# One decoder step on one core: the order of keys and values, barriers around prompt attention, the first feed-forward pair, and the sums of the first norm

### What does this kernel compute?

```python
def _rmsnorm(x, w):
    xf = x.astype(jnp.float32)
    y = xf * lax.rsqrt(jnp.mean(xf * xf, axis=-1, keepdims=True) + RMS_EPS)
    return (y * w.astype(jnp.float32)).astype(x.dtype)

def _layer(x, pos, mem_k, mem_v, ssm_init, conv_buf, ffn_buf, attend, lw):
    xn = _rmsnorm(x, lw["norm1_w"])
    z, xbc, dt_raw, q, k, v, qm, gates = _split_cols(xn @ lw["w_in"], IN_SPLITS)
    ...
    q = _partial_rope(q.reshape(b, l, ATT_HEADS, ATT_HEAD_DIM), pos)
    k = _partial_rope(k.reshape(b, l, KV_HEADS, ATT_HEAD_DIM), pos)
    v = v.reshape(b, l, KV_HEADS, ATT_HEAD_DIM)
    y_att = attend(q, k, v).reshape(b, l, ATT_WIDTH)
    ...
    h = x + merged @ lw["w_o"]
    u = _rmsnorm(h, lw["norm2_w"]) @ lw["w_up"]
    uc, ffn_new = _causal_dwconv(u, ffn_buf, lw["ffn_conv_w"], lw["ffn_conv_b"])
    ug, uv = uc[..., :D_FF], uc[..., D_FF:]
    h = h + (jax.nn.silu(ug) * uv) @ lw["w_down"]
```

### What was edited?

- Input and norm 1: the first transfer of the input holds 5 row tiles in place of 4. ScalarE makes all 8 squares (5 before). VectorE adds up six of them, and TensorE sums two single squares and that total: 15 one-column sums in place of 40. All norms now keep their partial sums in columns of their own, which VectorE adds up.
- Keys and values: the value tiles come first in the stream, then the keys; the turned values are copied while a key tile is made. The three barriers are gone; single waits stand in their place.
- Queries: both halves of the second query tile come before the first scores. The first two quarters of the first gate tile of the next stage, its own scores and its first page scores are issued between the last turns of prompt attention.
- Norm 2: ScalarE and VectorE also split each new row of h, scaled by the norm's weights but not normalised. TensorE makes the first pair out of these rows, with the sums and the spreading in between, and the result is multiplied by the factors afterwards (`act_copied`, `dve_scaled`). The second pair is the first that uses normalised rows.

```diff
+            kinds = 2 if summed else ALONE + 1
+
+            def sums_of(pe, squares, kind):
+                for c, r in enumerate(rows):
+                    mm = pe.matmul(psY[:, c * kinds + kind:c * kinds + kind + 1], squares[:, r], ones[:, 0:1], start=True, stop=True)
+                return mm
+
+            def pe_sums(pe):
                 if summed:
-                    acc, last = summed
-                    pe.wait_ge(sq_used, at["sq_used"] + KT - 1)
+                    pe.wait_ge(sq_used, at["sq_used"] + adds)
+                    sums_of(pe, acc, 0)
                     pe.wait_ge(sq_ready, at["sq_ready"] + KT)
-                    for c, r in enumerate(rows):
-                        pe.matmul(psY[:, c:c + 1], acc[:, r], ones[:, 0:1], start=True, stop=False)
-                        mm = pe.matmul(psY[:, c:c + 1], last[:, r], ones[:, 0:1], start=False, stop=True)
-                else:
-                    for k in range(KT):
-                        if k < SQ_ACT:
-                            pe.wait_ge(sq_ready, at["sq_ready"] + k + 1)
-                        else:
-                            pe.wait_ge(sq_used, at["sq_used"] + k - SQ_ACT + 1)
-                        for c, r in enumerate(rows):
-                            mm = pe.matmul(psY[:, c * KT + k:c * KT + k + 1], sq[:, k, r], ones[:, 0:1], start=True, stop=True)
-                mm.then_inc(sum_full, 1)
+                    sums_of(pe, summed[1], 1).then_inc(sum_full, 1)
+                    return
+                for k in range(ALONE):
+                    pe.wait_ge(sq_ready, at["sq_ready"] + k + 1)
+                    sums_of(pe, sq[:, k, :], k)
+                pe.wait_ge(sq_used, at["sq_used"] + adds)
+                sums_of(pe, acc, ALONE).then_inc(sum_full, 1)
...
                 if not summed:
-                    for k in range(SQ_ACT):
-                        act.wait_ge(x_in[k // (KT // 2)], 16)
+                    for k in range(KT):
+                        act.wait_ge(x_in[k // X_FIRST], 16)
                         act.activation(sq[:, k, :], src[:, k, :], ACT.Square).then_inc(sq_ready, 1)
...
+            def dve_scaled(dve, u):
+                par, k0 = slot(first_tiles, u)
+                dve.wait_ge(dense_free[par], k0 + 1)
+                dve.tensor_tensor(two(scaled[:, u, :]), two(scaled[:, u, :]), psLE[:, :, 0:HALF], ALU.mult).then_inc(t_ready, 1)
+
+            def act_copied(act, u):
+                par, k0 = slot(first_tiles, u)
+                act.wait_ge(dense_full[par], from_one(k0 + 1))
+                act.activation(two(scaled[:, u, :]), dps[:, par, :, 0:HALF], ACT.Copy).then_inc(dense_free[par], 1)
...
+                    dve.wait_ge(sq_ready, at["sq_ready"] + ALONE + 2)
+                    dve.tensor_tensor(acc[:], sq[:, ALONE, :], sq[:, ALONE + 1, :], ALU.add).then_inc(sq_used, 1)
+                    for k in range(ALONE + 2, KT):
+                        dve.wait_ge(sq_ready, at["sq_ready"] + k + 1)
+                        dve.wait_ge(sq_used, at["sq_used"] + k - ALONE - 1)
+                        dve.tensor_tensor(acc[:], acc[:], sq[:, k, :], ALU.add).then_inc(sq_used, 1)
...
                 dve.wait_ge(sum_full, at["sum"] + 1)
-                if not summed:
-                    link(dve.tensor_reduce(mean[:], psY[:, 0:(CH + 1) * KT].rearrange("p (c k) -> p c k", k=KT), AX, ALU.add))
-                dve.tensor_scalar(mean[:], psY[:, 0:CH + 1] if summed else mean[:], 1.0 / D, EPS, ALU.mult, ALU.add).then_inc(mean_ready, 1)
+                link(dve.tensor_reduce(mean[:], psY[:, 0:(CH + 1) * kinds].rearrange("p (c k) -> p c k", k=kinds), AX, ALU.add))
+                dve.tensor_scalar(mean[:], mean[:], 1.0 / D, EPS, ALU.mult, ALU.add).then_inc(mean_ready, 1)
                 dve.wait_ge(root_ready, at["root"] + 1)
                 dve.reciprocal(rs[:], rs[:]).then_inc(mean_ready, 1)
...
                 dve.wait_ge(sum_full, at["sum"] + 2)
+                if more:
+                    dve_scaled(dve, 0)
                 dst = plain if hi is None else t
                 for k in range(KT):
+                    if more and k == 4:
+                        dve_scaled(dve, 1)
...
+        X_FIRST = 5
         s0 = ExitStack()
         x_t = stage_sb(s0, "x_t", [P, KT, T])
 
         def act_load(act):
-            act.dma_start(x_t[:, 0:KT // 2, :], io["x_t"][:, 0:KT // 2, :]).then_inc(x_in[0], 16)
+            act.dma_start(x_t[:, 0:X_FIRST, :], io["x_t"][:, 0:X_FIRST, :]).then_inc(x_in[0], 16)
             act.dma_start(fea[:], io["fea"]).then_inc(fea_in, 16)
 
 
         def sp_load(sp):
             sp.dma_start(cst[:], io["cst"][:, 0:CST_A]).then_inc(cst_in, 16)
-            sp.dma_start(x_t[:, KT // 2:KT, :], io["x_t"][:, KT // 2:KT, :]).then_inc(x_in[1], 16)
+            sp.dma_start(x_t[:, X_FIRST:KT, :], io["x_t"][:, X_FIRST:KT, :]).then_inc(x_in[1], 16)
...
-                par, k0 = slot(n_kv, j)
+                par, k0 = slot(n_kv, 2 + j)
                 pe.wait_ge(dense_free[par], k0 + 1)
                 pe_rot(pe, raw, c_("rot"), rot_full)
 
+            for u in range(3):
+                pe_dense(pe, slot(n_kv, u), xn_hi, xn_lo)
             for u in range(2):
-                pe_dense(pe, slot(n_kv, u), xn_hi, xn_lo)
+                par, k0 = slot(n_kv, u)
+                pe.wait_ge(dense_free[par], k0 + 1)
             pe.wait_ge(cst_b_in, 16)
-            rotated(0)
-            pe_dense(pe, slot(n_kv, 2), xn_hi, xn_lo)
-            rotated(1)
-            pe_dense(pe, slot(n_kv, 3), xn_hi, xn_lo)
-            par, k0 = slot(n_kv, 3)
-            pe.wait_ge(dense_free[par], k0 + 1)
-
             for c in range(CH):
                 bank = psA if c < 2 else psY
                 for j in range(2):
                     mm = pe.transpose(bank[:, (c % 2) * 256 + j * P:(c % 2) * 256 + (j + 1) * P], vs[:, j, c * P:(c + 1) * P], ident)
             mm.then_inc(vt_full, 1)
+            rotated(0)
+            pe_dense(pe, slot(n_kv, 3), xn_hi, xn_lo)
             pe.wait_ge(vt_copied, 1)
             for half in range(2):
                 for j in range(2):
                     mm = pe.matmul(psA[half * TS:half * TS + TS, j * P:(j + 1) * P], vs[:, j, SEQ:T], ident, start=True, stop=True)
             mm.then_inc(vt_full, 1)
+            rotated(1)
...
                 if not last:
                     pe_project(pe, t + 1, 0)
+                if t == 0:
+                    pe_project(pe, 1, 1)
                 pe_scores_q(pe, t, 0)
                 if t:
                     pe_turns(pe, t - 1, 2)
-                if not last:
+                if t and not last:
...
+            pe.wait_ge(s_exp, (KT - 2) * CH + CH - 1)
+            pe_gate1(pe, 0, 0)
             pe_turns(pe, KT - 1, 2)
+            pe_own_scores(pe)
+            pe_gate1(pe, 0, 1)
             pe_turns(pe, KT - 1, 3)
+            pe.wait_ge(s_exp, KT * CH)
+            pe_scores(pe, 0)
...
+            dve_own(dve, link)
+            dve_scores(dve, 0)
             dve_y_q(dve, KT - 1)
-            dve.wait_ge(ylo_ready, KT)
-            dve.wait_ge(qbd_done, KT)
...
-            pe_own_scores(pe)
             for n in range(STEPS_S + 2):
                 b, c = divmod(n, CHUNKS)
-                if n < STEPS_S:
+                if 0 < n < STEPS_S:
                     pe_scores(pe, n)
                 if c == 3 and b >= 1:
                     pe_out(pe, b - 1)
-                if b < NB - 1:
+                if n >= 2 and b < NB - 1:
...
+        def act_rows(act, at):
+
+            for m in range(KT):
+                par, k0 = slot(n_wo, m)
+                act.wait_ge(dense_free[par], k0 + 1)
+                act.activation(y_hi[:, m, :], h_res[:, m, :], ACT.Identity, scale=f_("norm2", m)).then_inc(mg_hi_ready, 1)
+                act_square(act, m, at)
+
+        def dve_rows(dve, at):
+
+            for m in range(KT):
+                dve_residual_row(dve, n_wo, m)
+                dve.wait_ge(mg_hi_ready, KT + m + 1)
+                dve.scalar_tensor_tensor(y_lo[:, m, :], h_res[:, m, :], f_("norm2", m), y_hi[:, m, :].bitcast(F32),
+                                         ALU.mult, ALU.subtract).then_inc(mg_lo_ready, 1)
+                if m < KT - 1:
+                    dve_sum_square(dve, m, at)
         summed = (acc, sq2[:, 1, :])
 
 
-        norm2 = norm_stage("norm2", h_res, "norm2", xn_hi, xn_lo, summed=summed)
+        norm2 = norm_stage("norm2", h_res, "norm2", xn_hi, xn_lo, summed=summed, pooled=(2, 4), first_tiles=nstream[0])
...
-            pe_pair(pe, 0, us=(1,))
+            rows_ready = counted(mg_lo_ready, KT + 1)
+            first, second = slot(n_ffn, 0), slot(n_ffn, 1)
+            pe_dense(pe, first, y_hi, y_lo, ready=rows_ready, part=(0, KT - 1))
+            norm2.pe_sums(pe)
+            pe_dense(pe, first, y_hi, y_lo, ready=rows_ready, part=(KT - 1, KT))
+            pe_dense(pe, second, y_hi, y_lo, part=(0, 3))
+            norm2.pe_spread(pe)
```

(56 more changed lines are left out.)

126 lines of the change are left out of this document (64 added, 62 removed).

### Where does the old version spend its time?

The page is one execution under the profiler, slowest core; times in us unless marked ns, Lnnn a source line. Parts: engine busy times, 40 slices in busy tenths (PEclk is TensorE's granted clock), DMA queues, the critical chain, the costliest instruction groups (busy, mean ns, idle before and its releaser), DMA issues.

```text
span 1854.3 us, 35896 instructions
## 1 busy us (share of the span) xinstructions
PE 1773.0 (96%) x13998; PEld 1636.0 (88%) x13998; DVE 917.1 (49%) x1537; ACT 606.0 (33%) x1639; POOL 959.1 (52%) x1091
## 2 busy tenths in 40 slices
PE   7999999999999998998998999999998999999987
PEld 7889888999889998785776998779998999999987
DVE  4866677641774322655665632212225661562453
ACT  3454445523454200455443102321013430331231
POOL 3644444455444465320453634226666886886773
PEclk9999999999999999998999999999998999999998
DMA  3213222323132223111796355633221222222222
GB/s 147 69 57 106 95 68 84 106 58 127 47 106 95 92 80 113 38 55 46 264 306 204 140 183 183 220 121 95 80 80 57 80 86 86 80 80 91 80 74 100
DMA packets 53478, 198.50 MB, mean 107 GB/s; under 512 B 6353, under 2 KB 7378, under 8 KB 49618
## 3 DMA queue, kind: packets, MB, share of 16 engines
q1 hardware_dynamic: 41330, 133.13, 23.1%
q10 hardware_dynamic: 7200, 47.52, 6.9%
q0 software_dynamic: 4800, 15.73, 2.5%
HBM read 180.43 MB, written 15.92 MB: 106 GB/s over the span
## 4 chain that ended last, share of the span: by engine, by line
PE 82%; DVE 6%; ACT 4%; DMA 4%; issue 3%; POOL 1%; SPq 0%; POOLq 0%; DVEq 0%; ACTq 0%
PE dps L221 63%; DMA pages<-kv_pages_dram 2%; DVE cout L816 1%; DMA w_raw<-wstream_dram 1%; PE psLE L1543 1%; PE psY L1290 1%; PE psY L552 1%; PE psY L283 1%; ACT cs_rhs L611 1%; PE psY L488 1%; PE psLE L1987 1%; PE psLE L1949 1%; PE psA L1280 1%; PE psY L1566 1%; ACT cout L659 1%
## 5 line engine op out<-in xcount | busy, mean ns | idle before, releaser
L2416 POOL TENSOR_TENSOR w_lo<-w_raw,w_hi 128x256 fp32r<-128x256 f32 x804 | 685.0, 882 | 16.8
L2412 POOL TENSOR_SCALAR w_hi<-w_raw 128x1024 fp32r<-128x1024 f32 x201 | 215.4, 1072 | 706.3 <-PE dps L221 687.4
L221 PE MATMUL dps<-xn_hi,w_hi 128*128 128x288 f32 x2192 | 486.9, 304 | 14.6 <-DVE xn_lo L306 5.1
L221 PE MATMUL dps<-xn_hi,w_lo 128*128 128x288 f32 x2192 | 474.6, 298 | 0.0
L221 PE MATMUL dps<-xn_lo,w_hi 128*128 128x288 f32 x2192 | 474.3, 298 | 0.0
L221 PEld LDWEIGHTS dps<-xn_hi,w_hi 128*128 128x128 f32 x2192 | 360.3, 192 | 44.3 <-issue 35.8
L221 PEld LDWEIGHTS dps<-xn_lo,w_hi 128*128 128x128 f32 x2192 | 358.8, 192 | 0.0
L221 PEld LDWEIGHTS dps<-xn_hi,w_lo 128*128 128x128 f32 x2192 | 358.2, 191 | 0.0
L221 PE MATMUL dps<-y_hi,w_hi 128*128 128x288 f32 x864 | 187.1, 298 | 5.4 <-POOL w_lo L2416 5.4
L221 PE MATMUL dps<-y_hi,w_lo 128*128 128x288 f32 x864 | 186.0, 297 | 0.0
L221 PE MATMUL dps<-y_lo,w_hi 128*128 128x288 f32 x864 | 186.0, 297 | 0.0
(11 more groups left out here) (371 smaller groups left out, 2621.7 us busy)
## 6 DMA issues: line engine op xcount, KB each, us to landing
w_raw<-wstream_dram SPq DMA_DIRECT2D x217, 512.0 KB, 3.5
pages<-kv_pages_dram SPq DMA_DIRECT2D x68, 256.0 KB, 3.8
pages<-kv_pages_dram POOLq DMA_DIRECT2D x60, 256.0 KB, 4.0
st_in<-state_t_dram ACTq DMA_DIRECT2D x8, 1024.0 KB, 4.8
ssm_s_dram<-st_in ACTq DMA_DIRECT2D x8, 1024.0 KB, 5.6
kc<-mem_kt_dram ACTq DMA_DIRECT2D x4, 2048.0 KB, 8.5
vc<-mem_v_dram ACTq DMA_DIRECT2D x3, 2048.0 KB, 7.8
h_res<-x_t_dram ACTq DMA_DIRECT2D x1, 2304.0 KB, 9.1
```

Source lines behind the costliest of these rows:

```text
L221: mm = pe.matmul(dps[:, par, b, 0:cw], w, a[:, k, c0:c0 + cw], start=(k == 0 and j == 0), stop=(k == nk - 1 and j == 2))
L2412: pool.tensor_scalar(w_hi[:, par, :], w_raw[:, par, :], 1.0, 1.0, ALU.mult, ALU.mult).then_inc(w_hi_done, 1)
L2416: ins = pool.tensor_tensor(w_lo[:, par, at], w_raw[:, par, at], w_hi[:, par, at].bitcast(F32), ALU.subtract)
```

### How fast was the old version?

| what | value |
|---|---|
| median of 3 runs | 1859.08 us (1852.27 to 1859.51) |
| the profiled execution's own time | 1856.02 us |
| its span | 1854.3 us |
| TensorE busy in the span | 1773.0 us, 96% |
| VectorE, ScalarE, GpSimd busy | 49%, 33%, 52% |
| TensorE's share of the chain that ended last | 82% |
| 0 to 40 us (norm 1, first dense tile) | TensorE busy 28.15 us |
| 726 to 741 us (end of keys and values, start of queries) | TensorE busy 11.44 us, clock 0.89 |
| 870 to 884 us (end of prompt attention) | TensorE busy 10.78 us, clock 0.65 |
| 890 to 1030 us (pages) | TensorE busy 133.25 us, DMA engines 78% busy |
| 1391 to 1412 us (norm 2, first feed-forward tile) | TensorE busy 15.64 us, clock 0.67 |

### What was expected?

TensorE, busy for 96% of the span, was taken to set the time. Gains of 7.5 + 7 + 0.5 + 5 + 6 = 26 us (1.4%) gave 1834 us, 8 times in 10 between 1821 and 1848.

### Faster or slower?

The edit saved 1.3% of the run time.

| | before | after |
|---|---|---|
| median | 1859.30 us (1852.27 to 1860.56, 4 runs) | 1833.31 us (1828.42 to 1838.51, 4 runs) |
| the profiled execution's own time, its span | 1856.02, 1854.3 us | 1838.51, 1836.8 us |
| TensorE busy | 1773.0 us, 96% | 1755.9 us, 96% |
| share of the chain by TensorE | 82% | 82% |

The ratio after to before is 0.9865, with a 95% interval of 0.9835 to 0.9894: faster by 25 us (20 to 31). The profiled execution of the changed kernel is the slowest of its four, so the two traces show only 17.5 us of difference.

What follows compares the result with a forecast made beforehand.

Steps and rivals of the forecast that it cites:

- Norm 1: First norm, before the first dense tile: fewer sums through TensorE let them end at about 17.5 us, not 25.1; 7.5 us gained.
- Keys and values: Key and value stage: barrier waits, the store wait and slow clock go; 8 us, less 1 for the last rotation's wait.
- The second query tile in one piece: Queries in prompt attention: the earlier second query tile moves work more than it saves; 0.5 us gained.
- End of prompt attention: Last products of prompt attention: gate quarters fill waits and low clock, 7 us gained, 2 given back in the pages behind.
- Norm 2: Output projection to feed-forward: filling with the first pair saves about 13 us, VectorE's slower rows lose some 7; 6 us net.
- The rival: Pages bound by transfers, extra ScalarE and VectorE work delaying the feed-forward beyond the saving: about 1868 us; slower given 0.03.

### Why was the prediction right, and where it was not?

The forecast was 1834 us; measured were 1833.3 us, 25 us (20 to 31) less than before. TensorE bounds the kernel, busy for 96% of the span before and after, and the main cause is that it needs less time at three places. At the first norm it makes fewer one-column sums (first dense tile at 25.4 us, 31.4 before). Around keys, values and queries three barriers are gone, with the half clock behind them. Around the second norm it makes a feed-forward pair where it waited at half clock (42.1 us, 46.6 before). It does not stand still less in total: 81.4 us before and 80.9 after, as more waits for cache pages and in the first norm took the place of those removed. What fell is its busy time, from 1773.0 to 1755.9 us. With the three barriers put back alone, and the new order kept, the kernel took 1846.6 us, 13.3 us more than the changed kernel (some 7 either way); the old order without barriers was not run. With the new norm 1 alone it took 6.5 us less than before, with the first feed-forward pair made of unnormalised rows alone 7.0 us less, and with the whole attention part alone (values ahead of keys, no barriers, work between the last turns) 8.8 us less. That the total came within 1 us of the forecast is in part luck. The five terms of the forecast, 26 us, are 20 us in the traces (6.0, 7.4, 2.2, about 0 and 4.5), and the three parts timed alone give 22. The timed difference of 25 us is itself known only to some 5 us.

- Norm 1, forecast 7.5 us by fewer sums on TensorE: 6.0 us in the trace (first dense tile at 25.4 us, 31.4 before) and 6.5 timed with the new norm 1 alone. The mechanism is as forecast. The sums ended at 18.2 us and not at 17.5, since VectorE's additions follow the last square (TensorE waited 2.5 us for them), and the scaling of the mean took 1.07 us where it had taken 0.17.
- Keys and values, forecast 7 us by the barriers and the store (the pieces that it names add up to 9.3 us, not to its 8, before it takes 1 off): 7.4 us in the trace, 2.35 ahead of the first value tile and 5.0 from there to the first query tile. Right, with the low clock behind the waits as part of it: the first query tile took 6.39 us and not 8.14.
- The second query tile in one piece, forecast 0.5 us: 2.2 us, the same in the three kernels with this code and no barriers (0.2 us longer than before with the barriers put back). The term was mis-sized; how much of it is the wait for the low part of the queries and how much the clock was not separated.
- End of prompt attention, forecast 7 us gained and 2 given back to the pages: this is the step that failed. Nothing was left of the 5 us net: the gain came and was given back. The first page scores start 15.9 us earlier than before, but the fourth only 11.3, the eighth 8.5 and the last 10.6, when the kernel was already 10.0 us ahead inside the sixth query tile. TensorE's waits for pages grew from 6.3 to 11.5 us. From the middle of the sixth query tile to the fourth dense tile behind the pages the traces show 227.7 us before and 227.6 after, and 226.2 with the attention part alone. Loading the first late group from SyncE in place of GpSimd cut its wait from 5.8 to 1.25 us, put one of 4.3 us on the next group of GpSimd, and left the time at 1833.7 us. The forecast took the pages as a rate (DMA engines 78% busy) and did not ask when the first late group can start. The sign for it is given only after the last products' result is copied (869.65 us), and GpSimd's first transfer starts 6.7 us later. That this late start is what bounds is not shown, since no kernel was run in which it is early.
- Part of the gain that was forecast there is not in every execution of the kernel before. The 4.53 us of the last products at half clock stood in its profiled execution, and again with the new norm 1 alone, where the code at the end of attention is the same. With the feed-forward pair alone changed, which also leaves that code alone, they took 2.38 us, and up to the first page scores 3.6 of the 4.8 us were won by which the whole stretch was shorter (222.9 us in place of 227.7). A row that stood in two of three executions was counted as a fixed cost of the program. Beside this third execution the new code is even the longer one in that stretch (227.6 and 226.2 us), with the clock at half for 17.1 us of it where that one had 10.2.
- Norm 2, forecast 13 us saved and 7 lost again, 6 net: 4.5 us up to the sixth tile in the trace and 7.0 timed with the pair alone. Filling saved about 11 (from the end of the projection to the third tile 27.4 us became 16.5) and the next three tiles cost 6.4 more (25.6 us after, 19.2 before). The forecast blamed VectorE alone for this second part. The trace shows GpSimd too: it does two rows of the norm, at 1397.43 and 1401.59 us, ahead of the weights of the fourth tile, which it splits from 1402.97 to 1408.9, and TensorE waits 1.43 us for them.
- The price of the low clock. Both low stretches of the kernel before, at the end of attention and around norm 2, entered the forecast as time to be won; half of their length would be 12 us. With products that nobody reads put in the gaps of the kernel before, and nothing else changed, the clock stayed at 1.00 through both gaps, and the kernel took 1854.4 us, 2.6 less (at most 5), not 12. At the end of attention 10.2 us at half clock went and 2.9 us were gained in the traces, though not every execution has them. Around norm 2, 13.7 us at half clock went and 2.0 us were gained. In the first feed-forward tile behind norm 2 the clock was worth nothing, 9.55 us with most of it at half clock and 9.57 at full, because VectorE's rows set the pace. So here a low clock cost only where TensorE itself was the slower one, and less than half of its length at both gaps.

The rival, a kernel slower by delays behind the norm and in the pages, had both its mechanisms seen, at 6.4 us in the tiles behind norm 2 and at 5.2 us more waiting for pages. Behind the norm less was lost than the filling saved; in the pages about as much was lost as the end of attention had gained.

### What carries over to other kernels?

In a kernel that one engine bounds, list that engine's waits and its avoidable work, and take out what another engine can do or what can be put behind something else; the parts add up here (6.5, 8.8 and 7.0 us alone, 25 together). Then count the engine's idle time again, since a removed wait can come back elsewhere. A barrier exposes the side work that lies right ahead of it: here the new order with barriers needed 35.7 us for keys and values, the old one 34.3, and the new one without them 29.3. Ahead of a stage that is fed by transfers, being early helps only if the first late transfer is early too; here the first late one began 6.7 us after its sign. And look at a second execution before counting a slow row as a gain to be had.

### What did the runs show of the hardware?

- The granted clock falls in other places from one execution to the next. In one execution of the kernel before the clock was 0.51 from 870 to 880 us; in the kernel with only the pair changed, which runs the same instructions there, it was 1.00 from 872 to 882. The mixer took 664.6 us (without the barrier behind it) in an execution with 23.9 us at half clock, 665.6 us with 27.3, and 670.2 to 670.4 us with 37.5, with the same instructions there behind either form of norm 1. Behind norm 2 a pair of 288-column products took 0.68 us at half clock and 0.42 at full. The Trainium skill, "TensorE: Matmul & The Clock Gate", section "Part 1: The HAM clock gate", gives these two levels as 1.2 and 2.4 GHz and ties them to how busy the engine has been; the kernel before with products put in its gaps agrees, since its clock stayed at 1.00 through both of them.
- GpSimd's first page transfer is slow to start. ScalarE's sign comes at 869.65 us, reading the page numbers ends at about 871.2, and the transfer starts at 876.37. The chain of waits has a stretch of 4.62 us of "issue" in it, and of 3.94 us in the kernel before and 5.26 us with the group moved to SyncE. SyncE's first transfer after the same sign starts 1.9 us after it. The Trainium skill, "DMA: Bandwidth & Descriptors", section "Specifications", puts GpSimd's path at about 1 us to the first byte and that of SyncE at about 0.6. The order of the two is the same here, but the times measured, from the sign to the start of the transfer, are 6.7 and 1.9 us; GpSimd's late start is far more than that figure would give, and here the measurement decides. What GpSimd does in that time the trace does not show.
